# Two output projections of a transformer kernel, swept by token half

## What was changed

In the last two output projections (X1 and F1), the last four weight units are kept in their buffers and swept twice: the two sums of token half 0 first, then the two of token half 1. A unit is marked as used in the second sweep. VectorE adds the sums in that order, and scales token half 0 before it adds those of token half 1. The counts that place the weight splits among these operations change with it.

```diff
@@ -263,7 +263,7 @@
 
         def pieces(prev):
 
-            return [(n, t) for t in range(NT) for n in range(2)] if prev[0] == "L" else [(n, t) for n in range(2) for t in range(NT)]
+            return [(n, t) for t in range(NT) for n in range(2)] if prev[0] == "L" or prev in ("X1", "F1") else [(n, t) for n in range(2) for t in range(NT)]
 
         def ahead(C, i):
 
@@ -629,7 +629,7 @@
                 log_exp_table()
                 for n, t in pieces(prev):
                     if (n, t) == (1, 1):
-                        past("o", 3, 2, prev)
+                        past("o", 3, 2 if prev in ("X1", "F1") else 2, prev)
                     act.wait_ge(vec_done, after_vec(f"res{n}{t}", prev))
                     square(xs[:, t, n * 512:(n + 1) * 512], "h", t, n)
                     if n:
@@ -1061,7 +1061,7 @@
                 link(ts(st[:, 9, t:t + 1], st[:, 8, 2 * t:2 * t + 1], 1.0 / D, EPS, ALU.mult, ALU.add), f"{'next' if stage else name}.base{t}")
 
             def normalise(src, dst, name, mark):
-                for t in range(NT):
+                for t in range(now[0] == "F1", NT):
                     dve.wait_ge(act_done, after_act(f"{name}.rstd{t}"))
                     if t and mark == "xn":
                         for n in range(2):
@@ -1127,6 +1127,28 @@
                 link(ts(n, r, float(np.pi), float(-2 * np.pi), ALU.is_gt, ALU.mult))
                 link(tt(r, r, n, ALU.add))
                 link(ts(cs[:, 0], r, PI, -PI, ALU.min, ALU.max), "trig.in")
+
+            def residual_by_tokens(then):
+
+                stage = VC.stage
+                for t in range(NT):
+                    for n in range(2):
+                        b = filled("o", 2 * n + t, (4, 4, 2, 4)[2 * n + t])
+                        if n:
+                            base("h", t, then)
+                        xv = xs[:, t, n * 512:(n + 1) * 512]
+                        link(tt(xv, b[:, :], xv, ALU.add), ("free", "o", 2 * n + t), f"res{n}{t}")
+                        if t and not n and then == "end":
+                            link(tt(rows_of(0)[:, 1, 0:W], xs[:, 1, 0:W], brow[:, D:D + W], ALU.mult), "gained")
+                    if t == 0:
+                        past("o", 2, 4)
+                        dve.wait_ge(act_done, SC.at("h.rstd0", then))
+                        VC.enter(then)
+                        if then == "end":
+                            link(stt(rows_of(0)[:, 0, :], xs[:, 0, :], st[:, 1, 0:1], brow[:, D:2 * D], ALU.mult, ALU.mult), "final0")
+                        else:
+                            link(ts(xn[:, 0, :], xs[:, 0, :], st[:, 1, 0:1], None, ALU.mult), "xn0")
+                        VC.enter(stage)
 
             def residual(then):
                 for n, t in pieces("X"):
@@ -1466,7 +1488,7 @@
                     low_of_bank("oT", h, h_hi[:, 2 * h:2 * h + 2, :], h_lo[:, 2 * h:2 * h + 2, :], f"oT{h}hi", f"o_lo{h}")
                 if l == 0:
                     mem_low(M_HL["X"], COL_F[1] + 8, cols2)
-                residual(f"F{l}")
+                (residual_by_tokens if l else residual)(f"F{l}")
 
             def ffn(l):
                 VC.enter(f"F{l}")
@@ -1492,7 +1514,10 @@
                              ("free", f"u{j}", i), *([f"h{j}"] if i else []))
                     dve.wait_ge(act_done, after_act(f"h{j}hi"))
                     link(tt(F_HL[j % 2][1], c, F_HL[j % 2][0].bitcast(F32), ALU.subtract), f"h{j}lo")
-                residual("C" if l == 0 else "end")
+                if l:
+                    residual_by_tokens("end")
+                else:
+                    residual("C")
 
             cross(0)
             ffn(0)
@@ -1575,8 +1600,6 @@
             cross(1)
             ffn(1)
             VC.enter("end")
-            dve.wait_ge(act_done, after_act("h.rstd0"))
-            link(stt(rows_of(0)[:, 0, :], xs[:, 0, :], st[:, 1, 0:1], brow[:, D:2 * D], ALU.mult, ALU.mult), "final0")
             dve.wait_ge(act_done, after_act("h.rstd1"))
             link(stt(rows_of(0)[:, 1, W:D], xs[:, 1, W:D], st[:, 1, 1:2], brow[:, D + W:2 * D], ALU.mult, ALU.mult), "final1")
 
@@ -1678,6 +1701,27 @@
                         if ends and t == 0:
                             end(ins, name, i0)
                     used(ins, *([(name, i0 + 1)] if ends else []))
+
+            def proj_by_tokens(name, us, src, first):
+
+                bs = [begin(name, i) if first else bank(PC, name, i) for i in range(4)]
+                kept = []
+                for t in range(NT):
+                    for n in range(2):
+                        for u in us:
+                            if t == 0:
+                                kept.append((at[0], unit(2, W)))
+                            m, w = kept[n * len(us) + us.index(u)]
+                            for kk in range(2):
+                                for q, (wp, sp_) in enumerate(passes(w, src)):
+                                    ins = mm(bs[2 * n + t][:, :], sp_[:, 2 * u + kk, t * P:(t + 1) * P], wp[:, kk, :],
+                                             start=first and u == us[0] and kk == 0 and q == 0,
+                                             stop=u == us[-1] and kk == 1 and q == 2)
+                            done = [(name, 2 * n + t)] if u == us[-1] else []
+                            if done or t:
+                                ins.then_inc(pe_done, PC(*done))
+                            if t:
+                                PC.marks["unit", m] = PC.n
 
             def proj_F(name, i0=0, src=H_HL, us=ALL, first=True, last=True, hi=None, lo=None):
 
@@ -2048,6 +2092,11 @@
                 values(2)
                 values(3)
                 proj_T("o", 2, us=(0, 1), last=False)
+                if l:
+                    for u in (2, 3):
+                        pe.wait_ge(vec_done, VC.at(f"o_lo{u}"))
+                    proj_by_tokens("o", (2, 3), H_HL, False)
+                    return
                 for n in range(2):
                     proj_T("o", 2 * n, us=(2, 3), first=False, **({} if n else MIXED))
 
@@ -2070,7 +2119,11 @@
                     proj_F(f"u{j}")
                     if j:
                         down(j - 1)
-                down(5)
+                if l:
+                    pe.wait_ge(vec_done, VC.at("h5lo"))
+                    proj_by_tokens("o", (0, 1), F_HL[1], False)
+                else:
+                    down(5)
 
             cross(0)
             ffn(0)
```

## The program it belongs to

```python
x = x + cross_attn(...)            # ends in o @ wo,  wo is 1024 x 1024
x = x + conv_ffn(...)              # starts with rms_norm(x), ends in (gelu(g) * u) @ w_down
...
return rms_norm_2(x, final_norm)   # x * rsqrt(mean(x*x) + eps) * gain
```

## Baseline

| what | value |
| --- | --- |
| median of three runs | 1764.6 us (1764.53 to 1764.84) |
| the profiled execution's own time | 1764.37 us |
| its span | 1762.6 us |
| TensorE matmul busy | 1753.2 us, 99% |
| VectorE busy | 1186.2 us, 67% |
| ScalarE busy | 1019.5 us, 58% |
| mean DMA rate | 174 GB/s |
| end of the chain of waits, share on TensorE | 97% |

### Its profile

The page is one execution under the profiler, slowest core; times in us unless marked ns, Lnnn a source line. Parts: engine busy times, 40 slices in busy tenths (PEclk is TensorE's granted clock), DMA queues, the critical chain, the costliest instruction groups (busy, mean ns, idle before and its releaser), DMA issues.

```text
span 1762.6 us, 26692 instructions
## 1 busy us (share of the span) xinstructions
PE 1753.2 (99%) x10536; PEld 1572.1 (89%) x10536; DVE 1186.2 (67%) x1574; ACT 1019.5 (58%) x1397; POOL 129.2 (7%) x204
## 2 busy tenths in 40 slices
PE   9999999999999999999999999999999999999998
PEld 8988898888989888888889989999999988899997
DVE  6856676666757586766668676765666987476654
ACT  7864566454676655644565856654446426565443
POOL 5000000000000000000000000500004550000000
PEclk9999999999999999999999999999999999999999
DMA  8655555565655565565666664565655515456663
GB/s 294 193 156 176 179 169 155 171 190 190 213 182 157 166 180 174 155 179 172 189 200 191 186 191 133 157 187 184 191 181 184 162 38 181 123 167 186 189 183 106
DMA packets 166188, 306.75 MB, mean 174 GB/s; under 512 B 12362, under 2 KB 24564, under 8 KB 165936
## 3 DMA queue, kind: packets, MB, share of 16 engines
q1 hardware_dynamic: 163168, 298.91, 55.0%
q0 software_dynamic: 2896, 6.15, 1.0%
HBM read 303.97 MB, written 1.05 MB: 173 GB/s over the span
## 4 chain that ended last, share of the span: by engine, by line
PE 97%; DVE 1%; ACT 1%; issue 0%; DMA 0%; DVEq 0%; ACTq 0%
PE bank L1656 52%; PE bank L1688 32%; PE bank L2087 3%; PE bank L2136 2%; PE bank L1719 1%; PE bank L1733 1%; PE bank L2008 1%; PE bank L2026 1%; PE bank L1741 1%; PE bank L1933 0%; PE bank L1898 0%; PE bank L1980 0%; PE bank L1788 0%; DVE arena L1432 0%; PE bank L1742 0%
## 5 line engine op out<-in xcount | busy, mean ns | idle before, releaser
L1038 DVE TENSOR_TENSOR weights_lo<-weights_raw,weights_hi 128x1024 fp32r<-128x1024 f32 x560 | 669.7, 1228 | 388.2 <-ACT weights_hi L572 384.3
L572 ACT ACTIVATE weights_hi<-weights_raw 128x1024 fp32r<-128x1024 f32 x560 | 576.6, 1056 | 419.0 <-DMA weights_raw<-in_w_in_dram 173.7
L1688 PE MATMUL bank<-h_hi,weights_hi 128*128 128x256 f32 x1376 | 358.5, 284 | 0.1
L1688 PE MATMUL bank<-h_hi,weights_lo 128*128 128x256 f32 x1376 | 357.5, 283 | 0.0
L1688 PE MATMUL bank<-h_lo,weights_hi 128*128 128x256 f32 x1376 | 357.4, 283 | 0.0
L1656 PE MATMUL bank<-weights_hi,h_hi 128*128 128x512 f32 x928 | 350.5, 392 | 0.1
L1656 PE MATMUL bank<-weights_hi,h_lo 128*128 128x512 f32 x928 | 347.8, 389 | 0.2 <-DVE h_lo L1439 0.2
L1656 PE MATMUL bank<-weights_lo,h_hi 128*128 128x512 f32 x928 | 347.5, 389 | 0.0
L1656 PE MATMUL bank<-weights_hi,arena_parts 128*128 128x512 f32 x928 | 269.9, 390 | 0.0
L1688 PEld LDWEIGHTS bank<-h_hi,weights_hi 128*128 128x128 f32 x1376 | 250.1, 192 | 1.0 <-issue 0.3
L1688 PEld LDWEIGHTS bank<-h_hi,weights_lo 128*128 128x128 f32 x1376 | 250.0, 192 | 0.6 <-DVE weights_lo L1038 0.2
(11 more groups left out here) (326 smaller groups left out, 1651.3 us busy)
## 6 DMA issues: line engine op xcount, KB each, us to landing
weights_raw<-in_w_in_dram SPq DMA_DIRECT2D x224, 512.0 KB, 3.6
weights_raw<-in_f_w_up_dram SPq DMA_DIRECT2D x96, 512.0 KB, 3.8
weights_raw<-in_f_w_down_dram SPq DMA_DIRECT2D x48, 512.0 KB, 3.7
weights_raw<-in_w_up_dram SPq DMA_DIRECT2D x40, 512.0 KB, 3.7
weights_raw<-in_c_w_pw_dram SPq DMA_DIRECT2D x24, 512.0 KB, 3.5
weights_raw<-in_ab_w_in_dram SPq DMA_DIRECT2D x20, 512.0 KB, 3.7
weights_raw<-in_w_mem_kv_dram SPq DMA_DIRECT2D x16, 512.0 KB, 3.8
weights_raw<-in_w_out_dram SPq DMA_DIRECT2D x16, 512.0 KB, 3.8
```

Of the source, the lines that this page charges most:

```text
L572: nc.scalar.activation(w_hi[:, q % SPLIT, 0:w], raw[:, n % RAW, 0:w], ACT.Copy).then_inc(hi_done, 1)
L1038: tt(w_lo[:, n % RAW, 0:w], raw[:, n % RAW, 0:w], w_hi[:, q % SPLIT, 0:w].bitcast(F32), ALU.subtract)\
L1688: return mm(bs[i][:, j, :], wp[:, kk, f * P:(f + 1) * P], sp_[:, 2 * u + kk, :], start=first and u == us[0] and kk == 0 and n == 0 and j == 0,
```

## Expected

The prediction took TensorE, 99% busy, to bound the kernel, with only what follows the last sum able to move. It set 3.0 us lost at X1 against 0.5 saved at the end, stating a 2.6 us loss: 1767.2 us, range 1765.2 to 1770.6.

## On the chip

New time over old: 1.0020, so close to no change.

The kernel after the change took 1768.09 us (median of 22 runs, 1766.88 to 1769.76) against 1764.62 us before (22 runs, 1764.26 to 1765.19). The ratio is 1.0020, 95% interval 1.0014 to 1.0026: 3.47 us slower. The runs also spread over 2.9 us, where those of the kernel before spread over 0.9 us.

What follows compares the result with a forecast made beforehand.

Steps and rivals of the forecast that it cites:

- within 0.2%: Whole kernel: the chance given that the time stays within 0.2% of the kernel before, 0.68.
- slower: Whole kernel: the chance given that the change makes it slower, 0.30; faster had 0.02.
- 3.0 late: After X1's projection: scaling of the second token half falls at 1553.4 against 1550.39, 3.0 us lost.
- 0.5 at the end: Kernel's end: a less crowded output may save 0 to 1 us, 0.5 by estimate.
- Its chain of steps: After X1's projection: second addition 1542.8, root by 1545.05, first copy done 1546.1, subtractions until 1548.6, fourth addition until 1551.9.
- The rival that ScalarE makes its copies earlier: At X1: if ScalarE copied earlier than read, time stays near 1764.5 us; no chance of its own given.
- the early scaling frees nothing: After X1's projection: scaling the first half, 0.77 us, already lies inside the 1.48 us wait, so moving it frees nothing.
- The prediction had them fill the gap: TensorE after X1's sums: only the first half's transposes are there to fill the 3.0 us lost.
- the clock was only a way past 0.2%: TensorE after X1: some 3.6 us of idling lowers the granted clock, first matmuls slow, 1770 us; no separate chance.
- the 0.2 us that the prediction allowed: Kernel's end: last addition and the last quarter's 0.75 us scaling keep their place to about 0.2 us.

## Afterwards

### Why the prediction held, and where its terms were off

The prediction was 1767.2 us, range 1765.2 to 1770.6, a loss of 2.6 us; the kernel took 1768.09 us, 3.47 us more than the 1764.62 before, inside the range. The direction and the mechanism were right; the clock was left out of the sum and belonged in it. The measured loss, 0.20%, lies on the edge between its "within 0.2%" (0.68) and its "slower" (0.30). Its own terms, 3.0 late less 0.5 at the end, make 2.5 and not the 2.6 that it states.

- **The main cause is where two weight splits were put.** The change moved two of the next projection's four splits from ahead of the first addition to between the two token halves. VectorE's queue then held, ahead of the third addition, a wait of 2.58 us for ScalarE (which reaches its copies only after the root of the first half), two subtractions of 2.36 us and the scaling of 0.75 us. The fourth addition, with which everything after starts, came 3.11 us after the last sum instead of 0.27: 2.84 us late, where the prediction had 3.0. Its chain of steps was met one by one: less the 0.98 us by which the profile after was late already, the second addition started at 1542.96 (1542.8 predicted), the first subtraction, behind its copy, started at 1546.23 (1546.1), the second ended at 1548.59 (1548.6) and the fourth addition at 1551.75 (1551.9). With only these two splits moved behind the fourth addition, and the sweep and the early scaling kept, the kernel took 1764.27 us against 1764.64 before: the loss was gone. The rival that ScalarE makes its copies earlier did not come true: the first began at 1546.05, 0.04 us after the root.
- **That the early scaling frees nothing: right, and in the queue it can cost.** In the kernel before, scaling the first half lay inside the wait for the root of the second. In the changed kernel its transposes did not start early either, since the last of their banks came free only with the fourth addition (TensorE idle 2.26 us until then). The prediction had them fill the gap, and that step was wrong, though its sum did not hang on it. With all four splits ahead of the first addition the kernel still took 1766.16 us, because the scaling waited 1.48 us for the root with the third addition behind it; with that scaling put behind the fourth addition as well, 1764.35 us. The Trainium skill, "PSUM — Partial Sum Buffer", section "Engine vs sequencer instructions", calls the queues of ScalarE and VectorE strict FIFO (first in, first out); the trace agrees: the third addition, its sum ended, started only after 2.58 us of waiting, 2.36 us of subtractions and the scaling.
- **That the clock was only a way past 0.2%, and no term of the sum: mis-sized.** The prediction kept a fall of TensorE's granted clock out of its central sum and priced it at 1770 us in full. Five of the 22 runs came near that (1769.58 to 1769.76, the five with the lowest mean granted clock, 0.997), but a part of it belongs to the median run too. In the profiled execution after the change TensorE was busy for 0.53 of the 2 us from 1550 to 1552, and from 1554 to 1556 the granted clock was 0.50, which is 1.2 of 2.4 GHz. With 36 instead of 12 matmuls without a use in the gap it stayed at 1.00 and the kernel took 1766.97 us: 1.12 us of the median go with the clock, 0.44 us in the profiled execution. The Trainium skill, "TensorE: Matmul & The Clock Gate", section "What's actually happening", names a busy state at 2.4 GHz and an idle one at 1.2, the latter entered after idling; the trace agrees, with 1.00 ahead of the gap and 0.50 behind it.
- **That the kernel's end gains about half a us: borne out by the traces, within the noise of the runs.** From the issue of the last output to the end it took 2.8 us instead of 3.3, and the last addition came 0.18 us later, within the 0.2 us that the prediction allowed. The first half's output had been issued 5.2 us ahead of the last one, against 1.1 us before, and so was probably out of its way; no run tests that reason. With the sweep in the last projection alone the kernel took 1764.15 us against 1764.57, but the ratio, 0.9989 to 1.0006, does not exclude no change.
- **The sum closes:** 2.84 of late addition, 1.12 of clock, less 0.42 at the end makes 3.54 us, against 3.47 measured. The last of the three is not clear of noise, so the sum is no better known than to some tenths.

### What to carry to other kernels

Work that is moved earlier on an engine that runs in order also moves ahead of whatever stands behind it: before moving it, write down that engine's queue with the time at which each wait can end, and look at the first operation the path needs. Filler work (here the splits of the next weights) belongs where the engine waits for something that ends later anyway, and behind the last operation of the path if its user comes late enough: here the third weight unit was wanted only 5.8 us after the next projection began. A loss that leaves TensorE idle should be priced with a share of a clock fall, not with all or nothing.

### What the runs showed of the hardware that was not expected

The granted clock fell in the profiled execution with one split between the halves (0.50 from 1554 to 1556), and not in the one with all four ahead (1.00), though TensorE's gaps ahead of the transposes were nearly the same: 1.12 and 0.88 us in the one, 1.09 and 0.88 us in the other. TensorE's timeline of the one with one split between, then TensorE's timeline and the stretch of the one with all four ahead:

```profile
1550.90 1.09 PE L1777 MATMUL bank<-constants_sb,arena 128*128 128x128 f32 x8 [1.12 <-DVE x_tokens L1140]
1552.87 1.72 PE L1777 MATMUL bank<-constants_sb,arena 128*128 128x128 f32 x8 [0.88 <-DVE arena L1069]
```

```profile
1551.12 1.09 PE L1777 MATMUL bank<-constants_sb,arena 128*128 128x128 f32 x8 [1.09 <-DVE x_tokens L1140]
1553.09 1.18 PE L1777 MATMUL bank<-constants_sb,arena 128*128 128x128 f32 x8 [0.88 <-DVE arena L1069]
```

```profile
1554.00:1556.00 2.00, 2.00 (x18) 1.82 (x17) 1.20 (x3) 1.87 (x5) 0.00 (x0) 1.00 0.00 0
```

So one profile each does not set these two kernels apart. The mean granted clock of every run shows that both fall in some executions and not in others: with all four splits ahead three of the 11 runs had 0.998, with one split between five of 11, and the rest 0.999 or 1.000. After the change 14 of the 22 runs had 0.998 or less.

The same program then has times up to 2.9 us apart (1766.88 to 1769.76 after the change), while kernels whose gap was short or filled spread over 0.7 to 1.3 us and had 0.999 or 1.000 in every run whose clock is on record. Within a program the slow runs are mostly those with the lower mean clock, though not run for run: with all four splits ahead one run of 0.999 took 1768.03 us, more than the three of 0.998 (1767.38 to 1767.58). What decides whether an execution falls stays open.
